# Expert weights with neighbouring rows on one partition, and strided stationary loads in the mixture of experts

**Profile.** How to read it: one execution, slowest core, us unless ns; L and a number is a source line. 1 busy time by engine, 2 the same in 40 slices (tenths; PEclk the granted TensorE clock), 3 DMA queues, 4 the chain that set the end, 5 groups by cost and what they waited for, 6 DMA issues and landing times. The chain is left out here.

```text
span 5298.5 us, 44106 instructions
## 1 busy us (share of the span) xinstructions
PE 4173.6 (79%) x16632; PEld 2130.8 (40%) x16632; DVE 1786.7 (34%) x2798; ACT 792.2 (15%) x1280; POOL 16.5 (0%) x20
## 2 busy tenths in 40 slices
PE   8995668979788778878996684699985675679996
PEld 3442112434365556533442243354443233344443
DVE  1113993131255455412113548310002528430001
ACT  0001331000221111100001212011111212111111
POOL 0000000000000000000000000000000000000000
PEclk9997778989887778889997685799998677779998
DMA  3321000123111222131121010189997011059997
GB/s 126 117 78 55 0 0 24 68 81 101 72 60 60 80 89 72 48 123 48 64 76 49 0 64 32 65 329 396 396 396 281 2 53 42 32 190 396 395 396 291
DMA packets 301108, 695.37 MB, mean 131 GB/s; under 512 B 12768, under 2 KB 18784, under 8 KB 299424
## 3 DMA queue, kind: packets, MB, share of 16 engines
q1 hardware_dynamic: 280832, 648.98, 33.1%
q10 hardware_dynamic: 17824, 36.04, 1.8%
q0 software_dynamic: 2304, 8.39, 0.4%
HBM read 651.96 MB, written 41.42 MB: 131 GB/s over the span
## 5 line engine op out<-in xcount | busy, mean ns | idle before, releaser
L177 PE MATMUL banks<-work_a,weight_ring 128*128 128x512 f32 x1280 | 567.4, 605 | 83.7 <-PEq L129 53.1
L177 PE MATMUL banks<-residual,weight_ring 128*128 128x512 f32 x1280 | 560.7, 601 | 58.4 <-PEq L129 58.4
L2243 PE MATMUL banks<-weight_ring,work_c 128*64 128x512 f32 x2240 | 525.1, 624 | 77.7 <-DMA weight_ring<-in_w 76.0
L177 PEld LDWEIGHTS banks<-work_a,weight_ring 128*128 128x128 f32 x1280 | 247.9, 194 | 402.5 <-issue 372.1
L177 PEld LDWEIGHTS banks<-residual,weight_ring 128*128 128x128 f32 x1280 | 246.9, 193 | 371.9 <-issue 371.9
L2243 PEld LDWEIGHTS banks<-weight_ring,work_c 128*64 128x64 f32 x2240 | 181.4, 144 | 413.5 <-issue 310.2
L177 PE MATMUL banks<-work_b,weight_ring 128*128 128x512 f32 x768 | 334.3, 592 | 4.9 <-DVE work_b L297 3.0
L2232 PE MATMUL banks<-tmp,work_b 128*128 128x128 f32 x2368 | 278.4, 279 | 34.8 <-DVEq L2324 34.8
L2331 DVE TENSOR_TENSOR tmp<-tmp,banks 128x512 f32<-128x512 f32 x35 | 24.1, 688 | 809.4 <-PE banks L2243 809.4
L2232 PEld LDWEIGHTS banks<-tmp,work_b 128*128 128x128 f32 x2368 | 271.4, 194 | 63.5 <-DVEq L2324 35.1
L2258 PE MATMUL banks<-weight_ring,tmp 128*64 128x512 f32 x1120 | 248.0, 594 | 29.0 <-ACT tmp L2289 29.0
(11 more groups left out here) (538 smaller groups left out, 4852.9 us busy)
## 6 DMA issues: line engine op xcount, KB each, us to landing
weight_ring<-in_w SPq DMA_DIRECT2D x210, 2048.0 KB, 18.6
weight_ring<-in_w_ada_chunks SPq DMA_DIRECT2D x24, 2048.0 KB, 14.2
weight_ring<-in_conv_w_in SPq DMA_DIRECT2D x16, 2048.0 KB, 13.6
expert_rows<-work_c ACTq DMA_DIRECT2D x35, 512.0 KB, 6.3
weight_ring<-in_ple_gate SPq DMA_DIRECT2D x8, 2048.0 KB, 13.4
weight_ring<-in_rwkv_w_rkvz SPq DMA_DIRECT2D x8, 2048.0 KB, 8.1
rwkv_scratch<-tmp ACTq DMA_DIRECT2D x48, 256.0 KB, 2.0
weight_ring<-rwkv_scratch SPq DMA_DIRECT2D x8, 1536.0 KB, 5.9
```

The costliest lines, as they stand in the source:

```text
L177: last = pe.matmul(bank, w[:, c, m:m + size], src[:, c, :], start=(c == 0), stop=(c == kc - 1))
L2243: ins = pe.matmul(k.ps[side[h], 2 + j, :], xb[:, c, side[h]], slots[j][h][:, c, :], start=(c == 0), stop=(c == DC - 1))
```

**Old kernel.**

- time, median of 3 runs: 5299.82 us (5294.9 to 5305.03)
- profiled execution, span: 5298.5 us
- PE busy: 4173.6 us (79%)
- PEld busy: 2130.8 us (40%)
- DVE busy: 1786.7 us (34%)
- ACT busy: 792.2 us (15%)
- DMA read and write, mean: 131 GB/s over the span
- expert weights in the trace: 210 transfers of 2048 KB

**Task.**

```python
def hierarchical_moe(h, rg_w, rg_b, re_w, re_b, w1, w3, w2):
    xf = h.reshape(N, D)                      # N = 512, D = 1024
    ...
    def run_block(args):
        toks, wts, e = args
        xb = x_pad[toks]
        hb = jax.nn.silu(xb @ w1[e]) * (xb @ w3[e])   # w1, w3: D x 512
        return (hb @ w2[e]) * wts[:, None].astype(xb.dtype)   # w2: 512 x D
    yb = lax.map(run_block, (row_tok..., row_w..., blk_expert))
    y = jnp.zeros((N + 1, D), h.dtype).at[row_tok].add(yb.reshape(n_rows, D).astype(h.dtype))
    return y[:N].reshape(B, S, D)
```

**Patch.** The loads of the expert weights, in the loop and ahead of it, give partition p the rows 8 p to 8 p + 7 of w1 and w3 and the rows 4 p to 4 p + 3 of w2, where it had rows p, 128 + p, 256 + p and so on. What one partition receives in one transfer then is one run of 16 KB in HBM and in the slot. Chunk c of the contraction now stands for the rows 8 p + c (4 p + c for w2), so the other operand is permuted alike: the gather loads every eighth column of `h_tok` as its stationary operand, and the transposes load every fourth column of `hidden`. Other weights are loaded as before.

```diff
--- before.py
+++ after.py
@@ -92,14 +92,19 @@
     def want(self, name, src, kc, cols):
 
         self.first.setdefault(name, len(self.queue))
-        self.queue.append((src, kc, cols))
+        self.queue.append((src, kc, cols, "(k p) n -> p k n"))
+
+    def want_rows(self, name, src, kc, cols):
+
+        self.first.setdefault(name, len(self.queue))
+        self.queue.append((src, kc, cols, "(p k) n -> p k n"))
 
     def want_halves(self, name, src, kc=DC):
         for q in range(src.shape[1] // 512):
             self.want(name, src[:, q * 512:(q + 1) * 512], kc, 512)
 
     def chunk(self, n):
-        _, kc, cols = self.queue[n]
+        _, kc, cols, _ = self.queue[n]
         return self.slot(n)[:, 0:kc * cols].rearrange("p (k n) -> p k n", k=kc)
 
     def feed(self, sp, consumed, limit=10 ** 6):
@@ -107,13 +112,13 @@
         self.used += consumed
         while self.issued < min(len(self.queue), self.used + SLOTS, limit):
             n = self.issued
-            src, kc, cols = self.queue[n]
+            src, kc, cols, order = self.queue[n]
             if src is None:
                 break
             if n >= SLOTS:
 
                 sp.wait_ge(self.weights_used, n - SLOTS + 1)
-            sp.dma_start(self.chunk(n), src.rearrange("(k p) n -> p k n", p=P)).then_inc(
+            sp.dma_start(self.chunk(n), src.rearrange(order, p=P)).then_inc(
                 self.weights_loaded[n % SLOTS], 16)
             self.issued += 1
 
@@ -2012,7 +2017,7 @@
 
     for name, kc, cols in (("w1_2", DC, F), ("w3_2", DC, F), ("w2_2", F // P, D)):
         for b in range(2):
-            k.want(f"experts{l}", k.ins[name][l, b], kc, cols)
+            k.want_rows(f"experts{l}", k.ins[name][l, b], kc, cols)
 
 
 def routing(k, l, rows_out):
@@ -2218,7 +2223,7 @@
 
                     sp.wait_ge(pair_used, i * 6 + (2 * j - 4))
                     for h in range(2):
-                        src = k.ins[name][l][bass.ds(expert[h], 1), :, :].rearrange("o (k p) n -> p (o k) n", p=P)
+                        src = k.ins[name][l][bass.ds(expert[h], 1), :, :].rearrange("o (p k) n -> p (o k) n", p=P)
                         sp.dma_start(slots[j][h], src).then_inc(loaded, 16)
 
         @block.tensor
@@ -2229,7 +2234,7 @@
                 for half in range(2):
                     for c in range(4):
                         for t in range(TC):
-                            ins = pe.matmul(k.ps[:, half, c * P:(c + 1) * P], h_tok[:, t, (4 * half + c) * P:(4 * half + c + 1) * P],
+                            ins = pe.matmul(k.ps[:, half, c * P:(c + 1) * P], h_tok[:, t, 4 * half + c:D:DC],
                                             pick[:, t * P:(t + 1) * P], start=(t == 0), stop=(t == TC - 1))
                     ins.then_inc(gathered, 1)
 
@@ -2247,7 +2252,7 @@
             def down(i):
                 pe.wait_ge(hidden_ready, i + 2)
                 for j in range(4):
-                    ins = pe.transpose(k.ps[:, 4, j * P:(j + 1) * P], hidden[:, j * P:(j + 1) * P], k.ident[:, :])
+                    ins = pe.transpose(k.ps[:, 4, j * P:(j + 1) * P], hidden[:, j:F:F // P], k.ident[:, :])
                 ins.then_inc(turned, 1)
                 pe.wait_ge(w2_loaded, i * 32 + 32)
                 pe.wait_ge(y_copied, i * 2 + 1)
```

**After the run.** Run time went up by 3.5%.

The changed kernel takes 5487.31 us (median of 4 runs, 5480.24 to 5494.51), against 5302.42 us for the kernel before, timed beside it: ratio 1.0347, 95% interval 1.0332 to 1.0361. It is 185 us slower, above the forecast range.

What follows compares the result with a forecast made beforehand. The prediction took the DMA engines to bound the expert stage, TensorE close behind: of 2.8 us saved per pair 2.1 would show, 33 x 2.1 = 70 us, 5300 - 70 = 5230 us, range 5190 to 5380.

Steps and rivals of the forecast that it cites:

- longer runs make the transfers faster: Expert stage weight transfers: 16 KB runs at 431 GB/s, a pair 30.4 us with its store, 2.8 us less.
- TensorE is close behind: Expert stage: TensorE's own work per pair is near 29.6 us, so only 2.1 of 2.8 us show.
- a strided load keeps most of its pace: Gather in the expert stage: its 64 stationary loads, 7.22 us or 113 ns each, stay nearly as fast when strided.
- the good case: Gather: strided loads keep most of their pace and the kernel takes 5230 us; chance 0.64 for faster.
- the strongest way to the other side: Gather: strided loads take twice as long, adding 7.2 us; TensorE sets a pair at 36.8 us, kernel 5420 us; slower 0.26.

**Why the prediction was wrong.**

The prediction was 5230 us, 70 us faster; the kernel took 5487.3 us, 185 us slower. The cause is the strided read of the gather's stationary operand: with it a load takes 240 ns where it took 113. With that stride alone, and the weights loaded in short rows as before, the kernel took 5489.65 us; with the 16 KB runs and the gather read contiguously it took 5218.59 us, and the kernel before took 5303.87 us beside these.

**Step: longer runs make the transfers faster. Right.** From the rates of 2 KB and 4 KB rows it came to 431 GB/s and 30.4 us a pair (two blocks of tokens, one pass of the loop). With the runs and contiguous loads the expert stage moved 429 GB/s without a gap, against 396 before, and a pair took 30.38 us. With the index permuted once in the copy that writes the tokens, the change is worth 5303.9 - 5218.6 = 85 us; the forecast for that case was 70 us. It took 2.1 us off a pair, and 85.3 us over 35 pairs are 2.4 us.

**Step: TensorE is close behind. Right.** Its own work per pair was put near 29.6 us against 30.4 us of transfers. In the kernel with runs and contiguous loads the first pair of the first expert layer, whose weights lay ready, took 3508.99 - 3479.57 = 29.42 us, and TensorE waits for weights 24.0 us in all, where it had waited 76.0 us. Two readings were off and change nothing here: the wait for weights came ahead of the product with w3, the second of a pair and not the first, and the lowest rate from 3600 to 3670 us was 384 GB/s and not 385.

**Step: a strided load keeps most of its pace. Wrong, and it decided the sign.** The prediction saw that the gather goes at the pace of its 64 loads (7.25 us, 113 ns each), that TensorE had only 0.8 us to spare against the new transfers, and that no row showed a load with such a stride. It then took the good case as the likelier one without a measurement behind it. Measured: 15.34 us, 240 ns a load, 2.1 times as long. TensorE then needs 37.52 us a pair, 7.1 us more than the transfers, so all that the runs gained lies idle: the DMA queue runs dry in every pair, and the kernel with the same stride and the old short rows takes 37.52 us a pair too. The loss does not grow in proportion to the stride. With the columns 8 bytes apart a load took 119 ns, with 16 bytes 235 ns, with 32 bytes 240 ns. The Trainium skill bears on this in "SBUF — State Buffer", section "Door 1: The DMA port swizzle": SBUF has lines of 16 bytes, and accesses keep full bandwidth when at least two in a row hit one line. The runs agree with that count: at 8 bytes two columns share such a line, at 16 and 32 bytes none do. By the same section one can stride over up to 4 float32 for free; the measurement differs, since a stride of 4 float32 (235 ns) cost nearly as much as one of 8 (240 ns). That the line of 16 bytes is the reason is argued from where the step lies; no run tried a distance between 8 and 16 bytes or moved the columns within a line.

**Step: the strongest way to the other side, loads twice as long, 5420 us. Right in kind, too small.** It put a pair at 36.8 us and about 3.5 us above the pair before (36.8 - 33.2 is 3.6). It missed in three terms: the loads grew by 2.1 times, not 2, and a pair took 37.52 us; a pair before took 32.9 us on average in the first layer ((4036.0 - 3476.1) / 17, from its first to its last transposes), not 33.2; and it left out the gather ahead of each loop. The gather's products in the whole kernel before:

```profile
L2232 PE MATMUL banks<-tmp,work_b 128*128 128x128 f32 x2368 | 278.4, 279 | 34.8 <-DVEq L2324 34.8
```

The whole account is this, by the groups of the two pages:

| term | before, us | after, us | difference |
|---|---|---|---|
| gather products, 2368 = 37 x 64, busy | 278.4 | 573.7 | +295.3 |
| products with w1 and w3, busy | 525.1 | 489.4 | -35.7 |
| wait of these for weights | 76.0 | 0 | -76.0 |
| sum | | | +183.6 |

The measured difference is 5487.3 - 5302.4 = 184.9 us. There are 37 gathers, one before each layer's loop beside the 35 in the loops, and those two lie on the path with nothing to hide them. The same three terms for the kernel with runs and contiguous loads give +0.5 - 31.5 - 52.0 = -83.0 us, measured -85.3 us.

The second term goes with TensorE's clock. Before, a product that followed a long wait for weights could be slow: 8.78 us behind a wait of 3.45 us, 7.09 us behind one of 1.74 us. The windows of these two products, and the one from 3500 to 4000 us (the columns are window, length, busy time of PE, PEld, DVE, ACT and POOL, granted clock, DMA share, GB/s):

```profile
3623.00:3632.00 9.00, 9.00 (x35) 2.90 (x35) 0.21 (x1) 0.00 (x0) 0.00 (x0) 0.81 1.02 408
3656.00:3663.00 7.00, 6.96 (x32) 2.21 (x32) 0.00 (x0) 0.36 (x1) 0.00 (x0) 1.00 1.03 411
3500.00:4000.00 500.00, 450.19 (x2502) 235.82 (x2501) 45.33 (x76) 71.97 (x106) 0.00 (x0) 0.97 1.04 396
```

The granted clock is 0.81 of full speed through the slow product and 1.00 through the other; 0.19 of 9 us are 1.7 us, which is what the slow product took more.

The changed kernel, which never waits for weights there, is at full speed in the same window:

```profile
3500.00:4000.00 500.00, 489.63 (x2192) 316.39 (x2190) 38.89 (x65) 64.71 (x95) 0.00 (x0) 1.00 0.84 347
```

So the slower kernel runs at the higher clock (1.00, that is the 2.4 GHz level, through this window), and the gather's products take 295 us more; the end of the waits and the clock give back 35.7 + 76.0 = 112 us of it.

**The strided transposes of `hidden` cost nothing.** Their loads went from 141 to 210 ns (medians of 140) at a stride of 16 bytes, but there are four in a pair, and TensorE waits 0.8 us for ScalarE behind them: from the start of the transposes to the start of the next product it is 3608.60 - 3607.17 = 1.43 us with the stride and 3610.22 - 3608.79 = 1.43 us without.

**What to carry to other kernels.**

When a permutation of the contraction index (the one that a product sums over) has to be paid somewhere, pay it once, in a copy that runs 8 times a layer, and not in an operand that TensorE loads again for every pair: here the permuting copies took 14.4 us instead of 8.8 us in the two layers together, off the gather's loop, while the strided loads cost 295 us in all. Look how long a load has to hide. In a chain of 128-column loads and 128-column products it has no time to hide, and here a slower load showed in full. Behind the products of 512 columns with w2 the loads were busy 92.6 us and had 159.2 us of idle time before them in the changed kernel, so there is room; no run strides those loads. And where two limits are 1 us apart, a term that no row measures decides the sign; measure that term by itself first, or give both outcomes nearly equal chances.

**What the runs showed of the hardware that was not expected.**

The time of a float32 load of 128 stationary columns follows the distance between columns in a step, not in proportion. In the gather, from its start to the start of the transposes, one profiled execution for each row, all at a granted clock of 1.00:

| columns apart | 64 loads, us | one, ns |
|---|---|---|
| 4 bytes | 7.25 | 113 |
| 8 bytes | 7.64 | 119 |
| 16 bytes | 15.04 | 235 |
| 32 bytes | 15.34 | 240 |

"TensorE: Matmul & The Clock Gate" of the Trainium skill, section "LDWEIGHTS (loading the stationary operand)", puts a load at its columns divided by 1.2 in ns, an estimate of 107 ns for 128 columns. The contiguous case, at 113 ns, is 6% above it; at 16 bytes and more it is 2.2 times that figure.

The cost of a run, worked out from 2 KB and 4 KB rows as 10 ns fixed and 75 ns for each 2 KB on one of 16 DMA engines, held far outside their range: it gave an estimate of 431 GB/s for 16 KB, and with those runs and contiguous loads the mean from 3500 to 3985 us was 429 GB/s.

ScalarE's writes depend on how the values lie as well. The copy of 128x512 float32 from PSUM took 602 ns with contiguous outputs, 608 and 621 ns when 4 and 2 neighbours lay together and the pieces were spread, but 1147 ns with single values 32 bytes apart and 1081 ns with single values 512 bytes apart.
